# Eight experts on 32-column matmul tiles: one slot shape of 96 tokens, unsplit float32, and a ring of 21 weight slabs

## The chip, the cores and the metric

One core of a Trainium2 chip runs the whole program. The metric is the time of one execution on the device in microseconds; the kernel before was timed three times and its median counts. The profile is one further execution.

## The reference

A two-layer trunk over 256 tokens of width 1024, in float32. Each layer has a mixer with three branches (stick-breaking attention, gated linear attention, cross-attention to a memory of 256 rows) and a feed-forward part. Layer 0 has a dense SwiGLU; layer 1, the last, has a mixture of eight SwiGLU experts, and it is this part that the change rewrites:

```
def swiglu(h, w_gate_up, w_down):
    gt, up = jnp.split(h @ w_gate_up, 2, axis=-1)
    return (jax.nn.silu(gt) * up) @ w_down

def moe_swiglu(h, w_router, w_gate_up, w_down):
    t = h.reshape(-1, dm)
    logits = (t @ w_router).astype(jnp.float32)
    top_val, top_idx = lax.top_k(logits, TOP_K)
    top_w = jax.nn.softmax(top_val, axis=-1)
    combine = jnp.sum(jax.nn.one_hot(top_idx, N_EXPERTS, dtype=jnp.float32) * top_w[..., None], axis=1)
    y = jnp.zeros_like(t)
    for e in range(N_EXPERTS):
        y = y + combine[:, e:e + 1] * swiglu(t, w_gate_up[e], w_down[e])
```

There are 8 experts, each token goes to 2 of them, and an expert's hidden width is 3584. One expert's weights are 1024 x 7168 and 3584 x 1024 in float32, 44 MB, and 352 MB for all eight. 256 tokens times 2 choices are 512 rows of work, 64 for an expert on average.

## The kernel before

**The trunk.** Weights come in slabs of 128 x 1024 (512 KB) through five buffers `w_raw`, loaded on SyncE's queue (L580). ScalarE rounds each slab to fp32r as `w_hi` (L884), VectorE takes the rest as `w_lo` (L1325), and TensorE multiplies in three passes, high by high, high by low and low by high (`passes`, L2092 to L2094). `PRE` is the number of trunk slabs.

**Routing.** After the last trunk product TensorE computes the logits (L2082), VectorE finds the two strongest experts of each token and a running position within each expert, and a 0/1 matrix `sel` picks the tokens of the first expert. TensorE multiplies `hn` by `sel` (L2221 in the trace, since a helper `mm` issues all float32 products) and gets that expert's tokens, turned, in PSUM.

**Slots.** Experts are handled in slots, one after another. A slot of the wide kind holds up to 128 tokens, a slot of the few kind up to 64. Slots 0, 3 and 6 are wide, slots 1, 2, 4 and 5 few (`FEW_AT`), and the loop from slot 7 on runs wide slots; up to four spare slots take the tokens that an expert's own slot can't hold. SyncE, TensorE, ScalarE and VectorE each have their own program for a slot and meet over semaphores.

**One slot.** Its weights are 42 slabs of 128 x 2048 (1 MB, L601). The hidden width is cut into four steps, of 1024, 1024, 1024 and 512. A step has `block(0, s)` (gate, 4 slabs, in the last step 2), `block(1, s)` (up, as many) and `down(s)` (4 slabs, in the last step 2). Between them `turn_hidden` turns the hidden values by TensorE transposes. TensorE also does in each slot: the scatter of the output of the slot before (after `block(0, 0)`), the turning of `sel` (`turn_choice`), finding the next slot's token numbers (`find_tokens`), which GpSimd then fetches, and turning the fetched tokens (`turn_tokens_of_next`). Its order of these is written out by hand.

**The two kinds.** A wide slot splits every slab: ScalarE writes `exp_hi` (L1185, ring of 6), VectorE `exp_lo` (L1764), and TensorE does three fp32r passes of 512 columns with a stationary operand of 128 tokens. A few slot doesn't split: TensorE multiplies float32 as it lies, with 64 tokens as the stationary operand, and gives the two halves of the weight columns to two 64-column halves of its array ("lanes"), with the outputs on partitions 0 to 63 and 64 to 127. Each float32 `mm` appears in the trace as two MATMUL records and two LDWEIGHTS records.

**The ring.** Loaded slabs have 14 places (`EXP_RAW`). SyncE issues the first expert load only after all trunk loads and a wait for the last merge; seven places lie over memory that the trunk has done with by then. A place is loaded again when TensorE has used it (`slab_used`).

**The end.** After the last slot (`down_by_columns`), ScalarE and VectorE split the output by halves, TensorE scatters it, VectorE adds it to `xs`, and SyncE stores two halves by columns.

Of the kernel before, what the change touches and what calls it, by code (L numbers as in the profile page):

```python
# [5 lines left out]
F32 = mybir.dt.float32  # L6
# [3 lines left out]
ALU = mybir.AluOpType  # L10
# [30 lines left out]
EXP_RAW, EXP_RING, LATE = 14, 6, 1  # L41
# [13 lines left out]
HT = DM // P  # L55
HT_END = STEP[-1][1] // P
assert EXP_SLABS % EXP_RAW == 0
assert EXP_SLABS % EXP_RING == 0


def few_before(i):

    return sum(FEW_AT[:i]) if type(i) is int else FEW_SLOTS


def is_few(i):
    return i < len(FEW_AT) and FEW_AT[i]

# [9 lines left out]
CAP, FEW = P, P // 2  # L78
FEW_AT = (False, True, True, False, True, True, False)
FEW_SLOTS = sum(FEW_AT)  # L80
OVER = 4
SLOTS = EXPERTS + OVER
OVER_FROM = EXPERTS - 1
# [83 lines left out]
def trunk(nc, x_in, mem_in, mix_norm_g, w_in, sb_q_g, sb_k_g, gla_a_up, gla_a_b, gla_o_g, ca_q_g,  # L167
# [10 lines left out]
    with ExitStack() as ctx:  # L178
# [28 lines left out]
        with ExitStack() as trunk_only:  # L207
# [6 lines left out]
            gqk = early("gqk", [P, NT, BW])  # L214
            gv = early("gv", [P, NT, BW])
            gr = early("gr", [P, NT, BW])
            cqT = early("cqT", [P, CA_HEADS, SEQ])
            ckT = early("ckT", [P, CA_HEADS, MEM])
            cv = early("cv", [P, NT, BW])
            scr = early("scr", [P, 5120])  # L220
# [4 lines left out]
            tok = early("tok", [P, NT, BW])  # L225
            sq = early("sq", [P, NT, BW])
            gain = early("gain", [P, DM])
            hn = early("hn", [P, NT, DM])
            xt0 = early("xt0", [P, 2, KT, SEQ], F32R)
            r1 = early("r1", [P, 8192], F32R)  # L230
# [4 lines left out]
        with nc.sbuf_tensor("exp_raw_a", [P, 10, EXP_SLAB], F32) as exp_raw_a:  # L235
            pass
        exp_lo_a = sb("exp_lo_a", [P, 10, EXP_SLAB], F32R)
        hs = sb("hs", [P, DM])
        exp_hi = sb("exp_hi", [P, EXP_RING, EXP_SLAB], F32R)
        xf = sb("xf", [P, KT, FEW])  # L240
        yf = sb("yf", [P, BW])
        with nc.sbuf_tensor("exp_raw_b", [P, 4, EXP_SLAB], F32) as exp_raw_b:
            pass
        exp_lo_b = sb("exp_lo_b", [P, 4, EXP_SLAB], F32R)
        xg = sb("xg", [P, 2, KT, P], F32R)
        with nc.sbuf_tensor("route_x", [P, NT, KT, P], F32) as route_x:
            pass
        with nc.sbuf_tensor("y_whole", [P, DM], F32) as y_whole:
            pass
        with nc.sbuf_tensor("hf", [P, 2, BW], F32) as hf:  # L250
            pass
        hts = sb("hts", [P, 2, HT, P], F32R)
        with nc.sbuf_tensor("xg_tok", [P, DM], F32) as xg_tok:
            pass
        hts_end = sb("hts_end", [P, 2, HT_END, P], F32R)
        sel = sb("sel", [P, NT, P])
        selT = sb("selT", [P, SEQ], F32R)
        small = sb("small", [P, 1024])
        ysp = hts[:, :, :, :].rearrange("p s k c -> p s (k c)")
# [34 lines left out]
        iota_c, iota_few = rev_tri, cum_tri  # L294

        def sm(a, *dims):
# [11 lines left out]
        iota_e = sm(96, E)  # L308
        w1, w2, wd = sm(104, NT), sm(106, NT), sm(108, NT)
        over, oidx, ozero = sm(112, E), sm(120, E), sm(128, E)  # L310
        order = sm(140, OVER)
        slotf = sm(144, 1 + SLOTS)


        slot_pos, slot_comb = sm(576, NT, SLOTS + 1), sm(608, NT, SLOTS + 1)
        count, key, rank, cap, few = (sm(240 + 8 * i, E) for i in range(5))
        rank_of_slot, base = sm(280, E), sm(288, OVER)
        pos, comb = sm(296, NT, E), sm(312, NT, E)
        ahead_of = sm(328, E, E)
        mk, mtmp = sm(640, SLOTS, E), sm(768, SLOTS, E)  # L320
# [42 lines left out]
        gathered, xg_hi, xg_lo, selt_turned, selt_ready = (sem(n) for n in (  # L363
            "gathered", "xg_hi", "xg_lo", "selt_turned", "selt_ready"))
        e_silu, e_h, e_turned, e_hi, e_lo, y_hi, y_lo, scattered, added = (sem(n) for n in (
            "e_silu", "e_h", "e_turned", "e_hi", "e_lo", "y_hi", "y_lo", "scattered", "added"))
        stored, y_half, tail_scattered = (sem(n) for n in ("stored", "y_half", "tail_scattered"))
# [3 lines left out]
        def split_number(i, j):  # L371

            return i * EXP_SLABS + (PRE + j + 1 - few_before(i) * EXP_SLABS)

        def lo_number(i, s):

            return i * STEPS + (s + 1 - few_before(i) * STEPS)

        def ring_use(i, j):

            ago = few_before(i) - few_before(wide_before(i)) if j < EXP_RING else 0
            return i * EXP_SLABS + (PRE + j - EXP_RING + 1 - ago * EXP_SLABS)

        def wide_before(i):

            if type(i) is not int:
                return len(FEW_AT) - 1
            return max([n for n in range(i) if not FEW_AT[n]], default=0)

        def in_lanes(a, lane):  # L390

            return a[lane * FEW:(lane + 1) * FEW]

        def few_hidden(s):
            return hf[:, s % 2, :].rearrange("p (a c) -> p a c", c=P)

        def few_turned(s):
            return ps[:, BW:2 * BW].rearrange("p (a c) -> p a c", c=P)

        def few_tiles(s):  # L400
            return STEP[s][1] // (2 * P)
# [7 lines left out]
        def stacked(s):  # L409
# [4 lines left out]
        exp_slots, exp_lo = (  # L414
            [a[:, n, :] for n in range(7)] + [b[:, 3, :]] + [a[:, n, :] for n in (8, 9, 7)]
            + [b[:, n, :] for n in (1, 2, 0)]
            for a, b in ((exp_raw_a, exp_raw_b), (exp_lo_a, exp_lo_b)))
        W_RAW_SLOT, GATES_SLOT, XT_SLOT, HN_SLOT = 8, 10, 11, 13
        assert len(exp_slots) == EXP_RAW
# [144 lines left out]
        def _(sp):  # L564
# [3 lines left out]
            sp.dma_start(hn[:, 1, :], memory_in[:, 1, :]).then_inc(first_tile[1], 16)  # L568
            for s, src in enumerate(flat):
# [12 lines left out]
            def expert_slabs(e, i):  # L582
                gate_up = moe_gate_up[0].rearrange("e (k p) n -> e p k n", p=P)
                down = moe_down[0].rearrange("e (k p) n -> e p k n", p=P)
                j = 0

                def load(src, n):
                    nonlocal j
                    if not is_first(i) or j >= EXP_RAW:
                        sp.wait_ge(slab_used, i * EXP_SLABS + (PRE + j - EXP_RAW + 1))  # L590
                    if j == W_RAW_SLOT:
                        sp.wait_ge(lo_ready, PRE)
                    if j == GATES_SLOT:
                        sp.wait_ge(norm_done, NT * (3 * LAYERS))
                    if j == XT_SLOT:
                        sp.wait_ge(slab_used, PRE)
                    if j == HN_SLOT:
                        sp.wait_ge(gathered, 2)
                        sp.wait_ge(h_stored, 16)
                    dst = exp_slots[j % EXP_RAW].rearrange("p (k n) -> p k n", k=n)  # L600
                    sp.dma_start(dst, src).then_inc(more_ready[j % EXP_RAW], 16)  # L601
                    j += 1

                def cols(c, w):
                    n = EXP_SLAB // w
                    for k in range(0, KT, n):
                        load(gate_up[bass.ds(e, 1), :, k:k + n, c:c + w]
                             .rearrange("e p k n -> p (e k) n"), n)

                def rows(s):  # L610
                    c, w = STEP[s]
                    n = EXP_SLAB // DM
                    for k in range(c // P, (c + w) // P, n):
# [3 lines left out]
                for s, (c, w) in enumerate(STEP):  # L617
                    cols(c, w)
                    cols(D_EXP + c, w)
                    if s > 0:  # L620
                        rows(s - 1)
# [2077 lines left out]
```

## Time and profile before

| what | value |
|---|---|
| median of three executions | 1647.04 us (1646.48 to 1647.10) |
| the profiled execution | 1647.49 us |
| its span from first to last instruction | 1645.7 us |
| TensorE busy | 1561.1 us, 95% of the span |
| VectorE, ScalarE busy | 914.6 us, 781.8 us |
| moved by DMA | 484.84 MB, mean 295 GB/s |

The span is what the profiler saw between the first and the last instruction; the execution's own time is 1.8 us longer. The second view of the page cuts the span into 40 slices of 41.1 us. Busy time of TensorE is a sum over records that overlap by their pipeline; the distance between the starts of successive records is the better price of one.

### The profile page before, as it was taken

What the parts mean: (1) busy time and instruction counts of PE and PEld (TensorE: products, weight loads), DVE (VectorE), ACT (ScalarE), POOL (GpSimd) and SP (SyncE); (2) the same over time, 40 slices, a digit from 0 to 9 for tenths busy, and PEclk for the clock granted to TensorE, in tenths of its full rate; (3) what the DMA queues carried; (4) which work ended last, traced back from release to release, by engine and by line L of the source; (5) the groups of instructions that cost most, each with busy time, mean ns of one, the idle gap of its engine ahead of it and who ended that gap; (6) DMA issues with size and microseconds to landing.
All of it is one profiled execution on the core that took longest, in us unless ns stands there. A gap on an engine that the chain in (4) does not pass through costs nothing.

```text
span 1645.7 us, 19379 instructions
## 1 busy us (share of the span) xinstructions
PE 1561.1 (95%) x7486; PEld 1120.7 (68%) x7486; DVE 914.6 (56%) x789; ACT 781.8 (48%) x768; POOL 123.9 (8%) x126
## 2 busy tenths in 40 slices
PE   8999999999999999999999987799998877999998
PEld 6787887888888888887883322388732223888887
DVE  5755667555666556669961000299410001998985
ACT  5557554544555575557750000287400002877773
POOL 4211000000012110010400000002000000020000
PEclk9999999999999999999999999999999999999999
DMA  7555454756565545489999999999999999999990
GB/s 270 179 161 162 146 157 155 245 182 191 166 205 180 155 154 159 154 308 393 366 374 400 404 409 409 404 409 403 409 409 403 409 409 404 409 403 409 406 387 31
DMA packets 161651, 484.84 MB, mean 295 GB/s; under 512 B 13024, under 2 KB 15136, under 8 KB 161568
## 3 DMA queue, kind: packets, MB, share of 16 engines
q1 hardware_dynamic: 158512, 474.68, 78.2%
q0 software_dynamic: 3056, 8.99, 1.5%
q8 instruction: 60, 0.98, 0.2%
q14 instruction: 23, 0.19, 0.0%
HBM read 481.53 MB, written 2.10 MB: 294 GB/s over the span
## 4 chain that ended last, share of the span: by engine, by line
PE 75%; SPq 11%; DMA 8%; DVE 3%; POOL 2%; issue 1%; ACT 0%; DVEq 0%; POOLq 0%
PE pa L2092 18%; PE pa L2094 17%; PE pa L2093 17%; SPq L601 10%; DMA exp_raw_a<-in_moe_w_gate_up 7%; PE ps L2221 5%; PE pa L2221 4%; PE ps L2092 3%; PE ps L2094 3%; PE ps L2093 3%; DMA exp_raw_a<-in_moe_w_down 1%; DVE w_lo L1325 1%; DMA w_raw<-in_w_mem_kv 1%; PE ps L2529 1%; POOL hrs L743 1%
## 5 line engine op out<-in xcount | busy, mean ns | idle before, releaser
L1325 DVE TENSOR_TENSOR w_lo<-w_raw,w_hi 128x1024 fp32r<-128x1024 f32 x226 | 274.2, 1231 | 122.0 <-ACT w_hi L884 113.0
L884 ACT ACTIVATE w_hi<-w_raw 128x1024 fp32r<-128x1024 f32 (+1 forms) x228 | 237.0, 1054 | 146.8 <-PE pa L2094 145.4
L1764 DVE TENSOR_TENSOR exp_lo_a<-exp_raw_a,exp_hi 128x2048 fp32r<-128x2048 f32 x120 | 270.2, 2288 | 38.5 <-ACT exp_hi L1185 38.2
L1185 ACT ACTIVATE exp_hi<-exp_raw_a 128x2048 fp32r<-128x2048 f32 x120 | 228.1, 1918 | 75.2 <-DMA exp_raw_a<-in_moe_w_gate_up 34.9
L2092 PE MATMUL pa<-w_hi,r 128*128 128x512 f32 x600 | 239.7, 399 | 1.9 <-DVE r L1360 1.8
L2094 PE MATMUL pa<-w_hi,r 128*128 128x512 f32 x600 | 234.0, 390 | 0.0
L2093 PE MATMUL pa<-w_lo,r 128*128 128x512 f32 x600 | 233.9, 390 | 0.0
L2092 PE MATMUL pa<-exp_hi,xg 128*128 128x512 f32 x448 | 177.9, 397 | 11.6 <-DVE exp_lo_a L1764 11.2
L2094 PE MATMUL pa<-exp_hi,xg 128*128 128x512 f32 x448 | 175.5, 392 | 0.0
L1954 DVE TENSOR_TENSOR hs<-pa,hs 128x512 f32<-128x512 f32 (+1 forms) x16 | 10.0, 625 | 272.6 <-PE pa L2221 272.6
L2221 PE MATMUL pa<-exp_raw_a,xf 128*64 128x512 f32 (+1 forms) x704 | 142.4, 541 | 20.1 <-DMA exp_raw_a<-in_moe_w_gate_up 19.9
L2092 PEld LDWEIGHTS pa<-w_hi,r 128*128 128x128 f32 x600 | 112.6, 188 | 29.2 <-issue 3.2
L1278 ACT ACTIVATE hs<-pa 128x512 f32<-128x512 f32 (+1 forms) x16 | 8.7, 544 | 256.7 <-PE pa L2221 256.7
L2094 PEld LDWEIGHTS pa<-w_hi,r 128*128 128x128 f32 x600 | 112.6, 188 | 24.2
L2093 PEld LDWEIGHTS pa<-w_lo,r 128*128 128x128 f32 x600 | 112.8, 188 | 21.9
L2092 PE MATMUL pa<-w_hi,xt 128*128 128x512 f32 (+1 forms) x320 | 123.2, 385 | 3.0 <-DVE xt L1360 2.7
L2094 PE MATMUL pa<-w_hi,xt 128*128 128x512 f32 (+1 forms) x320 | 121.3, 379 | 0.0
L2093 PE MATMUL pa<-w_lo,xt 128*128 128x512 f32 (+1 forms) x320 | 121.3, 379 | 0.0
L2221 PEld LDWEIGHTS pa<-exp_raw_a,xf 128*64 128x64 f32 x704 | 46.4, 136 | 108.7 <-issue 59.0
L2093 PE MATMUL pa<-exp_lo_a,xg 128*128 128x512 f32 x304 | 119.5, 393 | 0.0
L1764 DVE TENSOR_TENSOR exp_lo_b<-exp_raw_b,exp_hi 128x2048 fp32r<-128x2048 f32 x48 | 109.2, 2288 | 9.7 <-ACT exp_hi L1185 9.3
L2092 PEld LDWEIGHTS pa<-exp_hi,xg 128*128 128x128 f32 x448 | 84.9, 190 | 32.2 <-issue 14.4
(320 smaller groups left out, 2064.2 us busy)
## 6 DMA issues: line engine op xcount, KB each, us to landing
exp_raw_a<-in_moe_w_gate_up SPq DMA_DIRECT2D x152, 1024.0 KB, 18.3
exp_raw_a<-in_moe_w_down SPq DMA_DIRECT2D x88, 1024.0 KB, 16.5
exp_raw_b<-in_moe_w_gate_up SPq DMA_DIRECT2D x72, 1024.0 KB, 17.9
w_raw<-in_w_in SPq DMA_DIRECT2D x104, 512.0 KB, 4.3
exp_raw_b<-in_moe_w_down SPq DMA_DIRECT2D x24, 1024.0 KB, 16.8
w_raw<-in_ff_w_gate_up SPq DMA_DIRECT2D x44, 512.0 KB, 4.5
w_raw<-in_ff_w_down SPq DMA_DIRECT2D x22, 512.0 KB, 3.4
w_raw<-in_w_mem_kv SPq DMA_DIRECT2D x16, 512.0 KB, 5.2
```

What stands on the lines that cost most here:

```text
L601: sp.dma_start(dst, src).then_inc(more_ready[j % EXP_RAW], 16)
L743: pool.tensor_tensor(dst[:, 0:n], src[:, 0:n], half[:, 0:n], ALU.pow)\
L884: act.activation(dst, raw, ACT.Copy).then_inc(hi_ready, 1)
L1185: act.activation(exp_hi[:, j % EXP_RING, :], exp_slots[j % EXP_RAW], ACT.Copy)\
L1325: dve.tensor_tensor(dst, raw, hi.bitcast(F32), ALU.subtract)\
L1764: dve.tensor_tensor(exp_lo[j % EXP_RAW], exp_slots[j % EXP_RAW], exp_hi[:, j % EXP_RING, :].bitcast(F32), ALU.subtract)\
L1954: dve.tensor_tensor(hs[:, cols], pa[:, DM + s % 2 * BW:DM + s % 2 * BW + w], hs[:, cols], ALU.mult).then_inc(e_h, 1)
L2092: pe.matmul(dst, hi, m_hi, start=first, stop=False)
L2093: pe.matmul(dst, hi, m_lo, start=False, stop=False)
L2094: return pe.matmul(dst, lo, m_hi, start=False, stop=last)
L2221: return pe.matmul(dst, a, b, start=start, stop=stop, skip_group_check=True)
L2529: ins = pe.transpose(dst[:, a * P:(a + 1) * P], hs[:, a * P:(a + 1) * P], ident[:, :])
```

## The change

Every slot, spare ones too, has one shape: 96 tokens in three blocks of 32. For each block and each k the weight columns are dealt to four lanes of 32 columns of the array, each with a quarter of the columns (256, or 128 in the last step), and every product of the expert part is float32 as loaded. ScalarE and VectorE split no expert slab. The scatter works with four row lanes of 32, `sel` is turned by products instead of transposes, and `turn_hidden` has 6 transposes in place of 8 or 4 (3 in the last step). The ring has 21 places; the first 11 loads are issued between the last 20 trunk loads (`EARLY`), each behind a wait for the memory that it overwrites. Up to six spare slots are allowed. Places of trunk buffers in memory are rearranged so that this fits. The end copies the whole output, scatters tile by tile and stores by token tile.

```diff
-EXP_RAW, EXP_RING, LATE = 14, 6, 1
+EXP_RAW = 21
...
+LANE, LANES = 32, 4
+OUT = DM // LANES
...
-CAP, FEW = P, P // 2
-FEW_AT = (False, True, True, False, True, True, False)
-OVER = 4
+WIDE_BLOCKS, FEW_BLOCKS = 3, 3
+CAP, FEW = WIDE_BLOCKS * LANE, FEW_BLOCKS * LANE
+BLOCKS_AT = (3, 3, 3, 3, 3, 3, 3)
+FEW_SLOTS = 0
+OVER = 6
...
+            EARLY = {20: 1, 16: 1, 15: 1, 13: 1, 12: 1, 10: 1, 4: 1, 3: 1, 2: 1, 1: 2}
...
+                    if not is_first(i) or j >= EXP_RAW:
+                        sp.wait_ge(slab_used, i * EXP_SLABS + (PRE + j - EXP_RAW + 1))
+                    elif j == 0:
+                        sp.wait_ge(branch_lo, BRANCHES + 1)
+                    elif j == 1:
+                        sp.wait_ge(branch_lo, BRANCHES + 2)
+                    elif j == 4:
+                        sp.wait_ge(ca_max, LAYERS)
...
+                    elif j == 11:
+                        sp.wait_ge(lo_ready, PRE)
+                    elif j == 13:
+                        sp.wait_ge(slab_used, PRE)
...
                 sp.dma_start(dst, src).then_inc(raw_ready[s % RAW], 16)
+                for _ in range(EARLY.get(PRE - s, 0)):
+                    next(first_slabs)
...
-            sp.wait_ge(merge_step, NT * BRANCHES * LAYERS)
-            expert_slabs(0, 0)
...
-            act.wait_ge(slab_used, PRE)
-            expert_split(0, 0, 1)
             act.wait_ge(taken["rows"], residual("out", LAYERS - 1, 1))
             square(xs, 1)
-            expert_split(0, 0, 4)
...
+            def output(n, blocks):
+                act.wait_ge(slab_used, n * EXP_SLABS + PRE)
+                act.activation(yf[:, 0:blocks * OUT], ps[:, 0:blocks * OUT], ACT.Copy)\
+                    .then_inc(y_ready, 1)
...
+            def scatter(n, t, blocks, bank, at):
+                for b in range(blocks):
+                    for g in range(LANES):
+                        c = g * BW + at
+                        ins = mm(bank[:, c:c + OUT], lane(selT, g)[:, b, t * P:(t + 1) * P],
+                                 lane(yf, g)[:, b * OUT:(b + 1) * OUT], b == 0 and at == 0,
+                                 b == blocks - 1)
...
+            def turn_choice(i, blocks):
...
+                for b in range(blocks):
+                    for t in range(NT):
+                        for g in range(LANES):
+                            at = DM + b * SEQ + t * P
+                            ins = mm(lane(ps, g)[:, at:at + P], sel[:, t, b * LANE:(b + 1) * LANE],
+                                     ident[:, :], t == 0 and b % 2 == 0, True)
...
                 def block(bank, s):
...
-                        pe.wait_ge(lo_ready, split_number(i, j))
+                        pe.wait_ge(more_ready[j % EXP_RAW], slab_ready(i, j))
...
-                            for c in range(0, w, BW):
-                                ins = terms(pa[:, bank * DM + c:bank * DM + c + BW], xg, k,
-                                            slice(kk * w + c, kk * w + c + BW), k == 0, k == KT - 1)
+                            for b in range(blocks):
+                                at = bank * DM + b * wide
+                                for g in range(LANES):
+                                    c = kk * w + g * wide
+                                    ins = mm(lane(pa, g)[:, at:at + wide],
+                                             xf[:, k, b * LANE:(b + 1) * LANE],
+                                             exp_slots[j % EXP_RAW][:, c:c + wide],
+                                             k == 0 and b * wide % BW == 0, k == KT - 1)
...
                 def turn_hidden(s):
                     pe.wait_ge(e_h, i * STEPS + (s + 1))
-                    dst = ps[:, DM:2 * DM] if s < STEPS - 1 else pa[:, BW:2 * BW]
-                    for a in range(STEP[s][1] // P):
-                        ins = pe.transpose(dst[:, a * P:(a + 1) * P], hs[:, a * P:(a + 1) * P],
+                    for m in range(blocks * hidden_tiles(s)):
+                        ins = pe.transpose(turned_hidden(s)[:, m, :], hs[:, m * P:(m + 1) * P],
                                            ident[:, :])
...
                 def down(s, part):
...
+                            for b in range(blocks):
+                                for g in range(LANES):
+                                    c = kk * DM + g * OUT
+                                    ins = mm(lane(ps, g)[:, b * OUT:(b + 1) * OUT],
+                                             hf[:, s % 2, b * tiles + a, h * LANE:(h + 1) * LANE],
+                                             exp_slots[j % EXP_RAW][:, c:c + OUT],
```

## Rows read from the trace of the kernel before

**Rows 1.** The page's first two views: busy time, then 40 slices of the span.
```profile
PE 1561.1 (95%) x7486; PEld 1120.7 (68%) x7486; DVE 914.6 (56%) x789; ACT 781.8 (48%) x768; POOL 123.9 (8%) x126
...
DMA  7555454756565545489999999999999999999990
```

**Rows 2.** Stretches, slots 0, 1 and 7: length, busy per engine, PEclk, DMA, GB/s.
```profile
743.60:866.00 122.40, 120.22 (x552) 99.06 (x552) 105.56 (x92) 81.26 (x52) 17.68 (x1) 1.00 0.99 379
866.00:949.50 83.50, 81.48 (x404) 29.74 (x401) 5.95 (x10) 6.39 (x12) 1.01 (x1) 1.00 1.03 402
...
1518.00:1638.20 120.20, 120.20 (x553) 99.94 (x552) 99.74 (x55) 79.09 (x49) 2.22 (x1) 1.00 0.74 288
```

**Rows 3.** Timeline of TensorE, slots 1 to 2: start, length, work, records, idle before.
```profile
865.68 7.09 PE L2221 MATMUL pa<-exp_raw_a,xf 128*64 128x512 f32 x32
872.70 3.70 PE L2221 MATMUL ps<-y_whole,selT 128*128 128x512 f32 x8
876.33 5.37 PE L2221 MATMUL pa<-exp_raw_a,xf 128*64 128x512 f32 x24
...
898.34 0.61 PE L2221 MATMUL ps<-token_no,sel 128*128 128x2 f32 x4
898.88 7.09 PE L2221 MATMUL ps<-exp_raw_a,hf 128*64 128x512 f32 x32
...
927.13 3.62 PE L2221 MATMUL pa<-exp_raw_a,xf 128*64 128x256 f32 x32
930.69 0.66 PE L2629 MATMUL ps<-ident,hs 128*128 128x128 f32 x4
931.27 1.95 PE L2221 MATMUL pa<-exp_raw_a,xf 128*64 128x256 f32 x16
...
952.29 1.94 PE L2221 MATMUL pa<-exp_raw_a,xf 128*64 128x512 f32 x8 [0.83 <-DMA exp_raw_a<-in_moe_w_gate_up]
954.84 1.94 PE L2221 MATMUL pa<-exp_raw_a,xf 128*64 128x512 f32 x8 [0.61 <-DMA exp_raw_a<-in_moe_w_gate_up]
```

**Rows 4.** Timeline, weight loads: a float32 product on the whole array, then on two lanes.
```profile
873.67 0.19 PEld L2221 LDWEIGHTS ps<-y_whole,selT 128*128 128x128 f32 x1 [0.24 <-issue]
874.10 0.19 PEld L2221 LDWEIGHTS ps<-y_whole,selT 128*128 128x128 f32 x1 [0.24 <-issue]
...
902.36 0.14 PEld L2221 LDWEIGHTS ps<-exp_raw_a,hf 128*64 128x64 f32 x2 [0.28 <-issue]
...
902.79 0.14 PEld L2221 LDWEIGHTS ps<-exp_raw_a,hf 128*64 128x64 f32 x2 [0.29 <-issue]
```

**Rows 5.** Timeline of TensorE in the trunk: a 32-column product, then 64x64 tiles.
```profile
117.78 2.07 PE L2127 MATMUL pa<-r,w_hi 128*32 128x256 f32 x16
...
177.76 1.09 PE L2221 MATMUL ps<-gv,scr 64*64 64x128 f32 x24
```

**Rows 6.** Timeline of TensorE, from slot 2 to slot 3.
```profile
1063.46 0.76 PE L2092 MATMUL pa<-exp_hi,xg 128*128 128x512 f32 x1 [4.99 <-DVE exp_lo_a L1764]
```

**Rows 7.** The page's groups, the trunk's split on ScalarE.
```profile
L884 ACT ACTIVATE w_hi<-w_raw 128x1024 fp32r<-128x1024 f32 (+1 forms) x228 | 237.0, 1054 | 146.8 <-PE pa L2094 145.4
```

**Rows 8.** Timeline of TensorE: the first record of slot 0.
```profile
743.73 0.48 PE L2092 MATMUL pa<-exp_hi,xg 128*128 128x512 f32 x1
```

**Rows 9.** Timeline after the last expert product: ScalarE and VectorE.
```profile
1638.27 0.60 ACT L1300 ACTIVATE hts<-ps 128x512 fp32r<-128x512 f32 x1 [2.12 <-PE ps L2094]
...
1641.01 1.41 DVE L1981 SCALAR_TENSOR_TENSOR xs<-ps,small,xs 128x512 f32<-128x512 f32 x2 [0.16 <-PE ps L2221]
```

**Rows 10.** Groups by line: adds to the residual, a 128-column product; busy us, mean ns.
```profile
L1868 DVE SCALAR_TENSOR_TENSOR xs<-ps,small,xs 128x1024 f32<-128x1024 f32 x14 | 17.5, 1279 | 78.4 <-PE ps L2221 78.4
...
L2221 PE MATMUL ps<-gv,scr 128*128 128x128 f32 x32 | 3.9, 275 | 0.0
```

**Rows 11.** Instruction fetches, then the largest of four groups of expert loads.
```profile
q8 instruction: 60, 0.98, 0.2%
...
exp_raw_a<-in_moe_w_gate_up SPq DMA_DIRECT2D x152, 1024.0 KB, 18.3
```

More of the change, by code:

```diff
@@ L390, in in_lanes @@
[L390 to L401, printed above, removed]
+        gathered, x_act, x_dve, selt_turned, selt_ready = (sem(n) for n in (
+            "gathered", "x_act", "x_dve", "selt_turned", "selt_ready"))
@@ L580, in _ @@
                 sp.dma_start(dst, src).then_inc(raw_ready[s % RAW], 16)
[L582 to L613, printed above, removed]
-                        load(down[bass.ds(e, 1), :, k:k + n, :].rearrange("e p k n -> p (e k) n"),
-                             n)
[L617 to L621, printed above, removed]
-                rows(STEPS - 1)
-            sp.wait_ge(merge_step, NT * BRANCHES * LAYERS)
-            expert_slabs(0, 0)
+                for _ in range(EARLY.get(PRE - s, 0)):
+                    next(first_slabs)
+            for _ in first_slabs:
+                pass
             sp.wait_ge(r_table, 1)
@@ L1216, in expert @@
[L1216 to L1232 removed]
+            act.wait_ge(h_stored, 16)
@@ L1286, in expert_few @@
-                hidden_whole(STEPS - 1)
-            expert(0, False, True)
+                tokens_left(i + 3, blocks_next)
+                hidden(STEPS - 1)
+            expert(0, blocks_of(0), 0, blocks_of(1))
             act.wait_ge(r_table, 1)
             slots = act.value_load(slot_i[0:1, 0:1], min_val=EXPERTS, max_val=SLOTS)
-            for i in range(1, len(FEW_AT)):
-                (expert_few if FEW_AT[i] else expert)(i, FEW_AT[i - 1], is_few(i + 1))
-            with act.Fori(len(FEW_AT), slots) as i:
-                expert(i, False, False)
@@ L1295, in _ @@
-            for c in range(0, DM, BW):
-                if c == 0:
-                    act.wait_ge(y_half, slots)
-                else:
-                    act.wait_ge(slab_used, slots * EXP_SLABS + PRE)
-                act.activation(ysp[:, 0, c:c + BW], ps[:, c:c + BW], ACT.Copy).then_inc(y_hi, 1)
+            for i in range(1, len(BLOCKS_AT)):
+                expert(i, blocks_of(i), blocks_of(i - 1), blocks_of(i + 1))
+            with act.Fori(len(BLOCKS_AT), slots) as i:
+                expert(i, FEW_BLOCKS, FEW_BLOCKS, FEW_BLOCKS)
@@ L1303, in _ @@
+            output(slots, FEW_BLOCKS)
         @block.vector
@@ L1815, in slot_tables @@
                 link(dve.tensor_scalar(cap, few, float(FEW - CAP), float(CAP), ALU.mult, ALU.add))
-                link(dve.tensor_tensor(over, count, cap, ALU.is_gt))
+                link(dve.tensor_tensor(excess, count, cap, ALU.subtract))
+                link(dve.tensor_scalar(over, excess, 0.0, None, ALU.is_gt))
+                for n in range(1, -(-(SEQ - FEW) // FEW)):
+                    link(dve.scalar_tensor_tensor(out=over, in0=excess, scalar=float(n * FEW),
+                                                  in1=over, op0=ALU.is_gt, op1=ALU.add))
                 link(dve.tensor_tensor_scan(oidx, over, ozero, 0.0, ALU.add, ALU.add))
@@ L2665, in expert_few @@
                 down(STEPS - 1, range(DN[STEPS - 1]))
[L2667 to L2669 removed]
+            expert(0, blocks_of(0), 0)
             pe.wait_ge(r_table, 1)
             slots = pe.value_load(slot_i[0:1, 0:1], min_val=EXPERTS, max_val=SLOTS)
[L2672 to L2675 removed]
@@ L2676, in _ @@
-            scatter_tail(slots)
+            for i in range(1, len(BLOCKS_AT)):
+                expert(i, blocks_of(i), blocks_of(i - 1))
+            with pe.Fori(len(BLOCKS_AT), slots) as i:
+                expert(i, FEW_BLOCKS, FEW_BLOCKS)
+            pe.wait_ge(x_act, slots + 1)
+            pe.wait_ge(x_dve, slots + 1)
+            pe.wait_ge(selt_ready, slots)
+            pe.wait_ge(y_ready, slots)
+            for t, bank in enumerate((ps, pa)):
+                scatter(slots, t, FEW_BLOCKS, bank, 0).then_inc(tail_scattered, 1)
```

643 lines of the change are left out of this document (193 added, 450 removed).

## The prediction

> **What bounds the kernel now.** I began with the page's slices. TensorE is busy in nearly all of them, which looks like one bound, but the DMA row shows two halves: it stands at 4 to 7 in the first 17 slices and at 9 from the 19th on [rows 1]. So the trunk runs on TensorE alone, and the expert part has two candidates.
>
> The stretches by slot tell them apart. Slot 0, a wide one, takes 122.4 us with TensorE busy for 120.2, and slot 7, also wide, 120.2 of 120.2: these are set by TensorE's three passes. Slot 1, a few one, takes 83.5 us at 402 GB/s [rows 2]. It runs ahead on what the ring had stored. Towards slot 2 each group of eight records ends in a wait for a load, and groups start 2.55 us apart (952.29, 954.84), which is the price of one 1 MB slab for DMA [rows 3]. A slot of 42 slabs costs DMA 42 x 2.55 = 107 us. So the few slots wait for DMA and the wide ones do not. There is a third, smaller cost: slot 3, a wide one, begins after an idle time of 5 us, most of it for the splitters, and its first record lasts 0.76 us where slot 0's lasted 0.48, so the wait costs clock too [rows 6, 8].
>
> From slot 0's first record at 743.73 [rows 8] to slot 7's end at 1638.2 [rows 2] the eight slots take 894.5 us, 111.8 each. That is the number to beat. DMA alone would take 107 a slot, so this is near its floor.
>
> **What the change must not do, and doesn't.** A spare slot would cost a whole slot. The 336 expert loads (four groups, of which one stands in [rows 11]) are 8 x 42, so none runs now. The reference's router on its drawn inputs gives 68, 64, 59, 66, 56, 68, 62 and 69 tokens: all under 96, again 8 slots.
>
> **The price of a slab.** A slab is 2 x 1024 columns. Per k of 128 rows there are 3 blocks x 4 lanes = 12 products of 256 columns, so 24 products and 48 MATMUL records a slab. What does a record cost, and how many run together?
>
> - One product on the whole array: records of 512 columns start 0.43 us apart (873.67, 874.10). On two lanes a pair starts every 0.43 us (902.36, 902.79) [rows 4]. Two lanes thus give exactly twice the work.
> - At 256 columns, 32 records on two lanes take 930.69 - 927.13 = 3.56 us; 16 pairs are 0.216 us each once 0.1 for the change of kind at the end is taken off [rows 3].
> - Four tiles of 64x64: 24 records of 128 columns span 1.09 us [rows 5]. One lasts 0.275 [rows 10], so they start within 0.82 us. One at a time at 0.109 (half of 0.216, rounded up) they would need 2.5. So more than two run at once on average. But they are two by two in rows and columns; four column tiles, with four different streams over all 128 rows, the trace doesn't show.
> - A narrow stationary operand doesn't make a record shorter: 16 records of 128x32 by 256 columns span 2.07 us [rows 5], 0.112 each once the last one's 0.28 is taken off. Slot 7's 504 passes of 512 columns take 120.2 us, 0.238 each at most [rows 2]: half the columns, half the time, whatever the width.
>
> I take four lanes as fully concurrent: the two-lane case loses nothing, and the 64x64 case shows more than two. Then a slab costs 48 / 4 x 0.216 = 2.59 us. In the last step's four gate and up slabs the records have 128 columns, 96 of them: 96 / 4 x 0.109 = 2.62. A slot's slabs come to 38 x 2.59 + 4 x 2.62 = 108.8 us. The bounds: from below DMA's 2.55; from above two lanes at a time, 5.18 us a slab.
>
> This is the core of the case. A wide slot stays about where it is, at 120 us with all its extras. A few slot's slabs cost TensorE 4 pairs x 0.43 = 1.72, so 42 x 1.72 = 72 us, and now 109. Work on TensorE in four slots grows by 37 us each, of which only the wait for DMA, up to 107, is free.
>
> **What TensorE does between slabs.** These add in full, because now nothing waits for DMA that could cover them.
>
> - Scatter. Now 8 records take 876.33 - 872.70 = 3.63, 0.2 more than 8 x 0.43, and the 32 before them 872.70 - 865.68 = 7.02, 0.15 more than 16 x 0.43 [rows 3], so the changes of kind cost 0.35. New: 2 tiles x 3 blocks, four row lanes at once, two records each: 12 x 0.216 + 0.35 = 2.9.
> - `turn_choice`: 6 groups x 2 records of 128 columns x 0.109 + 0.1 = 1.4 (same lane shape as the slabs, so hardly a change).
> - `turn_hidden`: four transposes take 931.27 - 930.69 = 0.58, 0.14 more than 4 x 0.109, and the records before them ran 0.1 over [rows 3], so 0.3 for the changes, rounded up. Three times 6: 2.9.
> - `find_tokens` as before, 898.88 - 898.34 = 0.54 [rows 3], with its change 0.7.
> - The 8 turned tokens and the last 3 hidden tiles together: 11 x 0.109 + 0.3 = 1.5.
>
> Sum 9.4, so a slot is 118.2 us. The 0.3 for a change of kind appears in the trace as the excess around every transpose group. The Trainium skill says the same (TensorEngine Tiling (Array Packing), Key Properties): a change of tiling mode drains the engine. By it an estimate would keep this term, and by the trace it is 7 changes x 0.3, 2 us a slot.
>
> **The copies and the adds.** ScalarE and VectorE lose 4 x 42 = 168 splits each. What they keep (copies of 768 columns, products, one add of 1.28 us per tile, [rows 10]) lies under blocks of 10 us. `slot_tables` is no longer spread out, but stands ahead of the first `e_h` under 8 slabs, 21 us. Slot 0 has 37 VectorE instructions more than slot 7 and 5.8 us more work [rows 2], so about 6 us, which is what it would cost without that cover. Nothing queued behind it is wanted earlier.
>
> **The loads.** DMA needs 107 us a slot and TensorE 118, so after the first fill the 21 places stay full, and the number of places earns nothing. Early loads: the 11 first loads go out between trunk loads. In the trunk ScalarE's split waited 145.4 us in all for TensorE to free `w_hi`, out of 146.8, so hardly for a load [rows 7]. A 1 MB load ahead of a trunk load delays it by 2.6 us, which this slack hides; I add nothing, and up to 3 us for the last four, where two lie close. SyncE's waits (`branch_lo`, `ca_max`, `slab_used`) hold the trunk loads behind them; all name things that happen before the slab then loaded is wanted. The gain is nil too: slot 0 starts when routing is done, not when its slab lands. ScalarE's two splits ahead of `square` disappear, but the two strongest are found only after TensorE's logits. I leave the start at 743.7.
>
> Instruction fetches grow: 60 packets of 16 KB now [rows 11], and some 25,000 more instructions are 100 more packets, 1.6 MB, 4 us of DMA that now has 11 us a slot to spare.
>
> **The end.** Last record, copy of 768 columns (0.60 for 512 [rows 9], so 0.8), 6 records 1.3 + 0.3, add 1.28 + 0.1, second add 1.28, and the store as now, 1645.7 - 1642.4 = 3.3 [rows 2, 9]. With waits 8.7, against 7.5 now.
>
> **The sum.** 743.7 + 8 x 118.2 - 2.9 (no scatter in slot 0) = 1686.4. With the end 1695.1. The execution's time lies 1.8 above the span: 1696.9. The median is 0.45 below the profiled execution (1647.04 against 1647.49): 1696.5 us, 3.0% slower.
>
> **Rivals.**
>
> - *Four lanes give less than four.* Four column lanes need four streams over the same rows. For it: no row has four. Against: two streams lose nothing [rows 4]. If only three lanes' worth comes, a slab is 3.45, 336 x 0.86 = 290 us more, 1986 us; two lanes' worth gives 1696 + 336 x 2.59 = 2567. Chance 0.09. Each 1% lost costs 8.7 us.
>   The Trainium skill (TensorE: Matmul & The Clock Gate, Part 3, Measured speedup) gives 3.07 for four row tiles and 2.38 for three column tiles. An estimate by its four-tile figure is a slab of 2.59 x 4 / 3.07 = 3.37, 262 us more, about 1959. Rows 4 disagree with any such loss for two lanes in a long run.
> - *The issue of instructions binds in the last step.* The 64x64 burst puts 48 instructions (24 records, 24 weight loads) into 0.82 us, 17 ns each [rows 5, 10]. A slab of 24 products is 96 instructions, 1.6 us, covered; one of 48 products is 192, 3.3 us in place of 2.62. Over 32 slabs 22 us: 1718. The burst need not be issue-bound, so this is an upper price. Chance 0.09.
> - *The other side: TensorE does not bind, because a 32-column record costs less than a 64-column one.* Place: every slab. It decides for the change once a slab is under 2.59 - 50 / 336 = 2.44 us. If TensorE fell behind DMA altogether, 315 slabs beyond the ring at 2.55 from 743.7 end at 1547, and with the end some 1570 us. Against it: the 128x32 row [rows 5]. Chance 0.04.
> - *Stalls of the kernel before weigh more than I count.* The change takes away the waits before slots 3 and 6 and their slow clock; this is in the sum already, since I add up from the start. No change at all would need 6 us a slot out of 9.4: 0.02.
>
> **How the numbers follow.** The forecast has 0.76: 1680 (records 1% cheaper, changes at half price: 8.7 + 8) to 1708 (records 1% dearer and 3 us of trunk delay). The range takes in the issue rival with a margin: 1680 to 1735, which leaves out the lost lanes and the other side. What can be told from no change is about 0.2%, 3.3 us. Faster 0.04, same 0.02, slower 0.94.
>
> **What would show it.** A slot of 118 us with TensorE busy and no wait for a load; groups of 48 records in 2.59 us; slot 0 starting at 743 to 744; DMA near 370 GB/s in the expert part; VectorE and ScalarE idle. A slab of 2.55 with waits for DMA would refute the bound; 3.3 or more, the concurrency; trunk products ending later than 731 us, the early loads.

## The result, and the profile after

The changed kernel took 1723.2 us in the median of four runs (1720.9 to 1725.9), the kernel before beside it 1647.1 us: a ratio of 1.046 (interval 1.044 to 1.0481). It is 4.6% slower where 3.0% was forecast, 26.7 us over the point and inside the range of 1680 to 1735, but outside the 1680 to 1708 that had most of the chance. The profiled execution took 1725.9 us with a span of 1724.1.

The page's busy times and slices come first, to be read against [rows 1]; then the chain's shares by engine, the fetches and the costliest expert groups with their idle time.

```profile
PE 1689.7 (98%) x22350; PEld 1230.3 (71%) x22350; DVE 530.0 (31%) x630; ACT 459.9 (27%) x598; POOL 90.2 (5%) x128
...
DMA  7554546656555548699999999999999999999960
...
q8 instruction: 176, 2.88, 0.7%
...
PE 94%; DVE 2%; issue 2%; POOL 1%; DMA 1%; SPq 0%; ACT 0%; DVEq 0%; POOLq 0%
...
L2052 PE MATMUL pa<-exp_raw,xf 128*32 128x256 f32 (+1 forms) x12288 | 601.2, 354 | 17.9 <-issue 17.9
...
L2052 PE MATMUL ps<-exp_raw,hf 128*32 128x256 f32 x5376 | 299.4, 381 | 0.0
```

TensorE is busy 98% of the span with three times the instructions. VectorE and ScalarE are down to 31% and 27% (56% and 48% in [rows 1]), and no wait for an expert load stands in the chain: the bound is the forecast one. But the gate and up products have 17.9 us of idle time that is put down to "issue", which is time in which TensorE waits for nothing that the profile shows. That is nearly all of the chain's 2%.

Next the stretches: slots 0, 1 and 7 (columns as in [rows 2]), and under them the last step's gate and up slabs, first in slot 0 and then in slot 7.

```profile
743.60:866.00 122.40, 118.33 (x2295) 75.77 (x2298) 14.96 (x58) 7.55 (x12) 1.13 (x1) 0.99 1.01 394
866.00:989.80 123.80, 120.57 (x2345) 80.19 (x2341) 8.28 (x13) 6.88 (x11) 1.00 (x1) 0.99 0.96 363
1597.00:1715.40 118.40, 118.29 (x2341) 76.31 (x2333) 8.28 (x13) 6.92 (x12) 0.99 (x1) 1.00 0.56 209
837.50:853.50 16.00, 11.93 (x281) 8.77 (x283) 0.98 (x2) 0.98 (x2) 0.00 (x0) 0.89 0.96 365
1688.10:1699.90 11.80, 11.80 (x382) 10.75 (x374) 0.98 (x2) 0.98 (x2) 0.00 (x0) 1.00 0.02 4
```

Slot 7, from 1597.1 to 1715.3, takes 118.2 us. Slot 1 takes 123.6. The slots end at 866.2, 989.8, 1110.3, 1234.6, 1356.2, 1476.9, 1597.1 and 1715.3 us. Over the forecast (118.2, and 115.3 for slot 0, which has no scatter) they are 6.6, 5.4, 2.3, 6.1, 3.4, 2.5, 2.0 and 0.0 us too long, 28.3 us in all. What slot 7 has that the others lack is an idle DMA: its last slab landed at 1665.9, and in its last step the queues move 4 GB/s instead of 365.

TensorE's timeline shows the place (start, length, work, records, idle time before). First the last step of slot 0, then that of slot 7.

```profile
836.79 0.87 PE L2331 MATMUL ps<-ident,hs 128*128 128x128 f32 x6
837.60 1.29 PE L2052 MATMUL pa<-exp_raw,xf 128*32 128x128 f32 x38
840.46 3.70 PE L2052 MATMUL pa<-exp_raw,xf 128*32 128x128 f32 x128 [1.57 <-issue]
846.66 1.70 PE L2052 MATMUL pa<-exp_raw,xf 128*32 128x128 f32 x25 [2.50 <-issue]
...
1686.65 5.42 PE L2052 MATMUL pa<-exp_raw,xf 128*32 128x128 f32 x192
1692.01 0.87 PE L2331 MATMUL ps<-ident,hs 128*128 128x128 f32 x6
1692.81 5.45 PE L2052 MATMUL pa<-exp_raw,xf 128*32 128x128 f32 x192
```

In slot 7, 192 records (two slabs) run through in 5.45 us. In slot 0 TensorE does exactly 128 records in 3.70 us and stands still for 2.50. 128 MATMUL records have 128 weight loads with them: 256 instructions. That is one fetch packet of 16 KB (2.88 MB in 176 packets): the kernel with step 1 in pieces, shown below, has 6144 more instructions and 24 more packets, 256 for each.

The trace also ties the stops to the packets in time. Packets start at 838.0 and 844.2 us, and TensorE resumes at 840.46 and 846.66. All thirteen stops of the changed kernel end 2.3 to 2.6 us after an instruction packet started; over this kernel and the ten experiments below, 223 of the 225 stops put down to "issue" in the expert part end 2.2 to 2.75 us after one. Outside the last step packets are about 6.9 us apart in every slot, because at 96 instructions in 2.59 us TensorE uses one up in that time. In the last step it uses one up in 3.5 us. There slot 7 gets them 3.5 to 4.4 us apart, while in slots 0 to 6 the packets that end a stop come 4.7 to 7.5 us after the one before.

This also explains why the excess varies. The idle times in the last steps of slots 0 to 6 are 4.1, 3.2, 1.8, 3.8, 2.7, 1.9 and 1.6 us, 19.1 in all. In slots 0, 1 and 3, which each have one stop of 2.0 to 2.5 us, the granted clock fell behind it, to 0.54 between 846 and 849 us, and the 16 or 20 us around these steps have 0.89, 0.91 and 0.92. I estimate its cost from that as 16 x 0.11, 20 x 0.09 and 20 x 0.08, 5.2 us in all. In the other four slots it stayed at 1.00. The remaining 4 us are 0.6 a slot. Records that finish singly where the flow broke off would account for them, which no run shows.

The steps that could be read straight off were the slab and the end. The timeline of slot 1's start, and then that of the end:

```profile
866.00 10.54 PE L2052 MATMUL pa<-exp_raw,xf 128*32 128x256 f32 x192
876.48 2.87 PE L2052 MATMUL ps<-yf,selT 32*128 32x256 f32 x48
879.28 1.07 PE L2052 MATMUL pa<-exp_raw,xf 128*32 128x256 f32 x16
...
1715.36 0.81 ACT L1181 ACTIVATE yf<-ps 128x768 f32<-128x768 f32 x1 [9.98 <-PE ps L2052]
1716.31 1.58 PE L2052 MATMUL ps<-yf,selT 32*128 32x256 f32 x24 [1.02 <-ACT yf L1181]
1718.06 1.28 DVE L1817 SCALAR_TENSOR_TENSOR xs<-ps,small,xs 128x1024 f32<-128x1024 f32 x1 [13.00 <-PE ps L2052]
1719.35 1.28 DVE L1817 SCALAR_TENSOR_TENSOR xs<-pa,small,xs 128x1024 f32<-128x1024 f32 x1
```

192 records of four lanes are four slabs: (876.48 - 866.00) / 4 = 2.62, and 2.59 without the 0.1 to 0.2 of the change of kind behind them. The whole array would take 0.216 x 192 = 41.5 us for them one by one. The scatter occupies 879.28 - 876.48 = 2.80.

### The profile page after: what moved, and what is told of

Same layout as the page of the kernel before. It is cut to its first block, busy times and chain, and to the rows that moved or that the text cites. A ratio compares the mean times of both kernels' runs of the same rounds, so it can differ in the third digit from the quotient of the medians.

```text
span 1724.1 us, 48508 instructions
## 1 busy us (share of the span) xinstructions
PE 1689.7 (98%) x22350; PEld 1230.3 (71%) x22350; DVE 530.0 (31%) x630; ACT 459.9 (27%) x598; POOL 90.2 (5%) x128
## 3 DMA queue, kind: packets, MB, share of 16 engines
q8 instruction: 176, 2.88, 0.7%
## 4 chain that ended last, share of the span: by engine, by line
PE 94%; DVE 2%; issue 2%; POOL 1%; DMA 1%; SPq 0%; ACT 0%; DVEq 0%; POOLq 0%
PE pa L2052 34%; PE ps L2052 23%; PE pa L1923 11%; PE pa L1925 11%; PE pa L1924 11%; PE ps L2331 1%; DVE w_lo L1244 1%; DMA w_raw<-in_w_mem_kv 1%; POOL hrs L739 1%; PE ps L2300 0%; POOL head_gains L668 0%; PE ps L1850 0%; PE ps L2225 0%; PE ps L2046 0%; PE pa L1958 0%
## 5 line engine op out<-in xcount | busy, mean ns | idle before, releaser
L2052 PE MATMUL pa<-exp_raw,xf 128*32 128x256 f32 (+1 forms) x12288 | 601.2, 354 | 17.9 <-issue 17.9
L2052 PEld LDWEIGHTS pa<-exp_raw,xf 128*32 128x32 f32 x12288 | 384.2, 110 | 221.6 <-issue 27.5
L2052 PE MATMUL ps<-exp_raw,hf 128*32 128x256 f32 x5376 | 299.4, 381 | 0.0
L2052 PEld LDWEIGHTS ps<-exp_raw,hf 128*32 128x32 f32 x5376 | 181.0, 111 | 108.0 <-issue 2.9
L1190 ACT ACTIVATE hf<-ps 128x512 f32<-128x512 f32 x24 | 14.3, 597 | 544.7 <-PE ps L2331 544.7
L1784 DVE COPY hf<-ps 128x256 f32<-128x256 f32 x24 | 10.2, 424 | 383.5 <-PE ps L2331 383.5
L1798 DVE TENSOR_TENSOR hs<-pa,hs 128x768 f32<-128x768 f32 (+1 forms) x32 | 27.4, 857 | 288.9 <-PE pa L2052 288.9
L1923 PEld LDWEIGHTS pa<-w_hi,xt 128*128 128x128 f32 x320 | 60.2, 188 | 15.8 <-issue 2.7
L1925 PEld LDWEIGHTS pa<-w_hi,xt 128*128 128x128 f32 x320 | 60.2, 188 | 11.4
L1924 PEld LDWEIGHTS pa<-w_lo,xt 128*128 128x128 f32 x320 | 60.2, 188 | 10.7
L1764 DVE SCALAR_TENSOR_TENSOR xs<-ps,small,xs 128x1024 f32<-128x1024 f32 x14 | 17.3, 1279 | 164.4 <-PE ps L2052 164.4
```

The source lines that it names most:

```text
L1190: act.activation(hf[:, s % 2, 0:m, :], turned_hidden(s)[:, 0:m, :], ACT.Copy)\
L1764: dve.scalar_tensor_tensor(out=xs_lane[:, t], in0=by_lane[:, :, t, :], scalar=slot_comb[:, t, column(i)], in1=xs_lane[:, t], op0=ALU.mult, ...
L1784: dve.tensor_copy(hf[:, s % 2, 4:2 * blocks, :], turned_hidden(s)[:, 4:2 * blocks, :]).then_inc(e_dve, 1)
L1798: dve.tensor_tensor(hs[:, 0:w], pa[:, DM:DM + w], hs[:, 0:w], ALU.mult)\
L1923: pe.matmul(dst, hi, m_hi, start=first, stop=False)
L1924: pe.matmul(dst, hi, m_lo, start=False, stop=False)
```

## The experiments

The forecast's own account lacked 28 us in the last step, and DMA's load was the visible difference between slots. My theory was now that TensorE waits for its own instructions: their fetches come late beside the slab loads, and 192 instructions a slab need a packet every 3.5 us, which they don't get. The rival was something of the products themselves (the short records, banks, an issue limit).

**Slab loads cut to an eighth, everything else alike.**

```diff
+ if not is_first(i):
+     dst, src = dst[:, 0:1, 0:256], src[:, 0:1, 0:256]
```

> The changed kernel, but from slot 1 on each slab load moves an eighth of its bytes (128 KB instead of 1 MB), so the weights of slots 1 to 7 are mostly old ones and the output is not the reference's. Theory: what the forecast lacks (26.7 us) is TensorE waiting for its own instructions in the last step of slots 0 to 6, because the fetches of 16 KB queue behind the slab loads. With DMA nearly idle these waits vanish and the time is 1697 to 1700 us. Rival: TensorE can't issue 192 instructions in 2.6 us whatever DMA does; then nothing changes, 1721 to 1726 us.

It took 1698.4 us (1698.2 to 1698.6), a ratio of 1.0307 (1.0289 to 1.0324). Slots 1 to 5 lose their stalls, as the stretch from 866 to 1480 us shows, and so does slot 0, whose last step already runs while few bytes move:

```profile
743.60:866.00 122.40, 122.40 (x2401) 79.19 (x2404) 14.97 (x58) 8.37 (x13) 1.14 (x1) 1.00 0.66 254
866.00:1480.00 614.00, 614.00 (x12141) 397.45 (x12137) 45.35 (x70) 36.04 (x57) 4.96 (x5) 1.00 0.18 53
837.50:849.00 11.50, 11.50 (x299) 9.02 (x296) 0.98 (x2) 0.98 (x2) 0.00 (x0) 1.00 0.17 50
```

Each slot after slot 0 is 118.1 us, and the time is within 1.9 us of the forecast's 1696.5. So the sum of TensorE's work was right and what was missing comes with DMA's load, not with the short records: these run here in 2.62 a slab.

**More instructions for the same work.** The gate and up products of step 1 go in two pieces of 128 columns each, with full loads; then the same with the small loads.

```diff
+ part = P if s == 1 else wide
+ for a in range(0, wide, part):
-     ins = mm(lane(pa, g)[:, at:at + wide], ...)
+     ins = mm(lane(pa, g)[:, at + a:at + a + part], ...)
```

> The changed kernel, but in step 1 the gate and up products of 256 columns are two of 128, so eight more slabs of each slot have 192 instructions instead of 96, with the same arithmetic. Priced by the records alone this adds 8 x 0.03 us a slot, 2 us in all: 1725 us; that is what is expected if the stalls belong to something else in the last step. Theory of the fetches: eight dense slabs are 1536 instructions, 6 fetches, which came at best 6 us apart under load where 3.5 are needed; 8 to 14 us a slot more, so 1785 to 1835 us, with TensorE idle in step 1 of slots 0 to 7.

> Both edits at once: small loads from slot 1 on (an eighth of each slab, so the output is not the reference's) and half pieces in step 1. Theory of the fetches: with DMA nearly idle even 12 dense slabs a slot find their instructions in time; 1698 us of the run with small loads plus 2 to 6 for the pieces, and a few more for slot 0, whose loads are whole: 1700 to 1712 us. Rival: TensorE can't issue or fetch at that rate for long in any case; then a good part of the 62 us that the half pieces cost stays, over 1730 us.

With full loads it took 1785.2 us (1784.4 to 1789.5), ratio 1.0832 (1.0814 to 1.085), 62.0 us over the change as made. That is the lowest end of what was expected with 6 us as the shortest distance between packets; the changed kernel's trace also has 4.7. First the instructions and fetch packets of the changed kernel and of this one, then the timeline of step 1 in slot 0, which now has the pattern that only the last step had:

```profile
span 1724.1 us, 48508 instructions
q8 instruction: 176, 2.88, 0.7%
...
span 1787.7 us, 54652 instructions
q8 instruction: 200, 3.28, 0.7%
...
766.43 3.72 PE L2052 MATMUL pa<-exp_raw,xf 128*32 128x128 f32 x127
772.01 3.75 PE L2052 MATMUL pa<-exp_raw,xf 128*32 128x128 f32 x128 [1.87 <-issue]
778.21 5.27 PE L2052 MATMUL pa<-exp_raw,xf 128*32 128x128 f32 x128 [2.45 <-issue]
```

With small loads it took 1712.3 us (1711.3 to 1712.9), ratio 1.0392 (1.0376 to 1.0408): 13.9 us over the small loads alone. In the profiled executions slot 0, whose loads are whole, grows by 10.3 us (115.4 to 125.7) and slots 1 to 7 together by 3.9, to 118.5 to 119.4 us each. The same added instructions cost 62 us under full loads and 14 where only slot 0 has them. So the number of instructions alone does not do it, and DMA's load alone does not either: in the changed kernel only the dense step stalls under it. It is the two together. The second result is 0.3 us above the end of its expectation.

**Fourteen places, no early loads.**

```diff
- EXP_RAW = 21
+ EXP_RAW, PLACED = 14, 21
- EARLY = {20: 1, 16: 1, 15: 1, 13: 1, 12: 1, 10: 1, 4: 1, 3: 1, 2: 1, 1: 2}
+ EARLY = {}
```

> The changed kernel with a ring of 14 places and no load issued among the trunk loads: the first one follows the last trunk load. Forecast's step: TensorE is the bound, so neither the 21 places nor the early loads earn anything: 1721 to 1726 us, slot 0 starting within 1 us of where it did. Rival: the early loads or the deeper ring hide something, and without them TensorE waits for loads in slot 0: some 5 to 20 us more.

It took 1722.5 us (1720.4 to 1724.2), ratio 1.0451 (1.0434 to 1.0469): the same as the change. Slot 0's first record starts at 744.38, against 744.34. While TensorE bounds, the deeper ring and the early loads are worth nothing, and they cost nothing.

**The order of the lanes.** Three products of one lane (one per block) in a row, then the next lane, instead of one product of each lane in turn.

```diff
- for b in range(blocks):
-     for g in range(LANES):
+ for g in range(LANES):
+     for b in range(blocks):
```

> The changed kernel with the loops over blocks and lanes exchanged in the gate and up products: three products in a row go to the same lane of 32 columns. Theory: each column tile works through its own products, and which tile the next instruction names matters little within a dozen or so: 1721 to 1730 us. Rival: lanes overlap only where neighbouring instructions name different ones; then the 28 gate and up slabs of a slot cost up to twice as much, over 1900 us.

Here my theory fell: 1988.6 us (1987.9 to 1989.1), ratio 1.2068 (1.205 to 1.2087). Slots are 154.6 us. Gate and up slabs of 256 columns take 3.9 us (four in 1143.62 - 1127.92 = 15.7), the down slabs, whose order I left, still 2.59. So four lanes give 4 x 2.59 / 3.9 = 2.7 when three neighbours name the same lane. The first rival of the prediction had three lanes' worth at 3.45 a slab and 1986 us. The time nearly meets it because 28 slabs at about 3.9 and 14 at 2.59 average 3.46; but it is the order of the instructions that decides. Four down slabs and four gate or up slabs from the timeline, then the stretch of all eight slots:

```profile
1117.54 10.57 PE L2052 MATMUL ps<-exp_raw,hf 128*32 128x256 f32 x192
1127.92 15.77 PE L2052 MATMUL pa<-exp_raw,xf 128*32 128x256 f32 x192
1143.62 0.87 PE L2331 MATMUL ps<-ident,hs 128*128 128x128 f32 x6
...
743.00:1976.00 1233.00, 1233.00 (x18633) 867.73 (x18635) 72.94 (x149) 55.70 (x89) 8.06 (x8) 1.00 0.79 278
```

TensorE never idles in it. In the last step 192 instructions take about 4.0 us instead of 2.62, and with DMA at 0.79 the fetches keep up.

**Two blocks where two are enough.** If a slot of three blocks is 11 us over DMA's 107 and a slot of two about 26 under it (2/3 x 108.8 + 8.5 = 81), a mixture should come to DMA's floor. Four slots have at most 64 tokens. In the first try slot 7 has two blocks and scatters slot 6's output by two as well, so that slot 6's third block, 5 tokens, is left out.

```diff
- BLOCKS_AT = (3, 3, 3, 3, 3, 3, 3)
+ BLOCKS_AT = (3, 2, 2, 3, 2, 3, 3)
- RANK_OF_SLOT = (0, 1, 2, 3, 4, 5, 6, 7)
+ RANK_OF_SLOT = (0, 1, 2, 5, 3, 6, 7, 4)
```

> The changed kernel with slots 1, 2, 4 and 7 of two blocks (64 tokens, for the four lightest experts of those that may be light) and slots 0, 3, 5 and 6 of three. Theory: a two-block slot costs TensorE 2/3 x 108.8 + 8.5 = 81 us, DMA 107; 4 x 118 + 4 x 81 = 796 us of TensorE against 858 of DMA, so DMA is the bound, it never stops, and the end follows the last load: 17 slabs landed when slot 0 starts, 319 more at 2.555 us from 744 is 1559, plus the last slabs and the end, 1575 us (1568 to 1592). Rival, if lanes or fetches cost more under load than in the all-three kernel: 1600 us or more.

> The kernel of the two-and-three run in another order: slots 0, 2, 3 and 5 have three blocks, slots 1, 4, 6 and 7 two, so that the slot ahead of the loop and the slots in it are of one kind and no part of an output is lost in the hand-over. Theory: TensorE's work (some 800 us) lies under the loads, DMA never stops from slot 0 to the last load, and the pace is the 2.65 to 2.70 us a slab that the two-and-three run had; the order of the slots changes nothing: 1608 to 1622 us, some 2% faster than the kernel before. Rival: with two light slots at the end or two heavy ones in a row the ring fills or empties at another time and DMA stands still for some of it: over 1625 us.

The first took 1614.8 us (1613.7 to 1616.0), ratio 0.9801 (0.9784 to 0.9817); the 1575 expected was missed by 40. The second, with the blocks (3, 2, 3, 3, 2, 3, 2) and two in the last slot, which computes everything, took 1614.7 us (1612.8 to 1617.8), ratio 0.9805 (0.9791 to 0.9818). It is about 2% faster than the kernel before. Its stretch from 866 us to the last load, and TensorE's timeline late in it:

```profile
866.00:1602.00 736.00, 686.20 (x13232) 437.97 (x13227) 48.64 (x79) 42.11 (x76) 6.94 (x7) 1.00 1.01 398
```

```profile
1492.68 1.93 PE L2052 MATMUL pa<-exp_raw,xf 128*32 128x256 f32 x32 [0.62 <-DMA exp_raw<-in_moe_w_gate_up]
1495.24 1.93 PE L2052 MATMUL pa<-exp_raw,xf 128*32 128x256 f32 x32 [0.63 <-DMA exp_raw<-in_moe_w_gate_up]
1497.79 1.93 PE L2052 MATMUL pa<-exp_raw,xf 128*32 128x256 f32 x32 [0.62 <-DMA exp_raw<-in_moe_w_gate_up]
```

Slabs are 2.55 us apart here, as in [rows 3], but DMA is full from 743 us on and the last load still lands only at 1600.8. Between 870 and 1480 us slabs land every 2.675 us on average. In the first try it is 2.68, and that is the miss: the expectation priced the 319 slabs that were still to land at 2.555, and 319 x 0.125 is 40 us.

**The same mixture without early loads.**

> The mixed kernel with the 21 places but no load issued among the trunk loads. Theory: where DMA is the bound, slabs that have landed early are worth their DMA time; 17 had landed when slot 0 began against 11 or 12 in the run with late loads, so 5 x 2.6 = 13 us more, less what the full ring at the end of slot 0 takes back: 1616 to 1630 us. Rival: the ring fills in slot 0 anyway, then nothing: within 3 us of the mixed kernel.

1622.3 us (1620.8 to 1622.7), ratio 0.9844 (0.9831 to 0.9858), 7.6 us slower than with them. The part of the change that was worth nothing where TensorE bounds is worth 7.6 us where DMA does.

**How near is DMA's floor, and do fetches still count there?** In the first of two kernels the third block's gate, up and down products are left out in every slot; in the second, all gate and up products go in pieces of 128 columns besides.

```diff
- for b in range(blocks):
+ for b in range(2):
```

> The changed kernel, but the gate, up and down products of the third block are left out in every slot (tokens 65 to 96 of a slot get wrong outputs), all else stays. TensorE's slabs fall to two thirds, 1.73 us, and a slot to 82 us, well under the loads. Theory: this is the floor that DMA sets for any mix of blocks; it lands slabs at 2.62 to 2.68 us on average (2.63 in the kernel before, 2.67 in the mixed one, both between 870 and 1480 us), 17 have landed when slot 0 starts, so the last one lands at 744 + 319 x 2.65 = 1589 and the time is 1585 to 1612 us. Rival: slabs could land at their bare 2.55 us if nothing held them back: 1570 us.

> The run with the third block left out, and all gate and up products in pieces of 128 columns: 28 slabs of a slot have 128 instructions instead of 64, at TensorE's same pace of 1.75 us, so that only the number of instructions and their fetches change (some 50 more fetches in all). Theory: in TensorE the denser stream stalls for fetches, but under the cover of the loads; the fetches take DMA's time, at the 0.15 us each by which the mixed and the before runs differ: 5 to 15 us more than the run without the halving. Rival: the stalls come out from under the loads, 20 to 80 us more; or fetches cost the loads nothing and the two runs agree within 3 us.

The first took 1609.0 us (1608.8 to 1609.1), ratio 0.9762 (0.9746 to 0.9778). With a third of TensorE's expert products gone it is 5.8 us under the mixture: TensorE costs no more than that in it. The second took 1661.4 us (1660.7 to 1663.8), ratio 1.0086 (1.0069 to 1.0103). I had expected 5 to 15 us for the added instructions, since TensorE has room; it was 52.5, as the rival said. The same stretch, first without and then with the halved pieces, and the largest wait of the second (total, count, longest):

```profile
866.00:1480.00 614.00, 494.10 (x8840) 285.57 (x8836) 44.36 (x70) 37.55 (x61) 4.96 (x5) 0.99 1.02 402
```

```profile
866.00:1480.00 614.00, 495.26 (x12692) 416.83 (x12688) 45.86 (x71) 36.53 (x58) 4.95 (x5) 0.95 1.01 391
...
PE pa L2052 <- issue: 147.5, 85, 3.0
```

TensorE is busy for as long, 494 and 495 us, but with 44% more instructions. Slots are 113 us on average and have 18.6 fetches, 6.1 us each, and TensorE stops for "issue" 97 times in them: with the DMA queues full throughout, that is the pace at which fetches came. The all-three kernel, with 18.4 packets in a slot of 118, 6.4 us each, needs just less than this on average and much more in its dense step.

## Why the prediction was right and where it missed

- *The bound.* Right. TensorE sets every slot, loads are never waited for, and VectorE and ScalarE are idle for most of the time.
- *The price of a slab, and four lanes.* Right: 2.59 forecast and measured, 2.62 in the last step wherever the instructions are there. (38 x 2.59 + 4 x 2.62 is 108.9, not 108.8; that is 0.8 us in all.) The concurrency was argued from two lanes and a 64x64 burst, which was thin. It held because the code names the lanes in turn, on which the prediction says nothing; with that order changed in two thirds of the slabs the time is 1988.6 us. That it held was in part luck. Of the figure of the Trainium skill (TensorE: Matmul & The Clock Gate, Part 3, Measured speedup), 3.07 for four row tiles, the trace shows no sign here: four column lanes gave 4.0 in this order and 2.7 in the other, and the scatter's four row lanes did 48 x 0.216 = 10.4 us of records in 2.80, 3.7 with the changes of kind.
- *Between slabs.* Right in the sum, 9.4. In the trace the scatter's slab is 2.94 us longer than a plain one (forecast 2.9), the choice 1.31 (1.4), each group of hidden tiles 0.94 (0.97), `find_tokens` 0.67 (0.7), tokens and last tiles 1.49 (1.5). Slot 7 is 118.2 us.
- *Copies, adds, `slot_tables`, the loads.* Right, they stay hidden; the trunk's products end at 730.95 us, not after the 731 that would have refuted the early loads. The start was 744.34 instead of 743.73, the end 8.8 instead of 8.7: 0.7 us together.
- *Instruction fetches.* This is the step that failed. The prediction put them at "4 us of DMA that now has 11 us a slot to spare". The number of packets was near (116 more, for 100), and their bytes cost little. But the prediction asked only what the packets cost DMA, not when TensorE would get them: beside the loads the packets of the dense step came 4.7 to 7.5 us apart, while 192 instructions a slab use one up in 3.5. It cost 28.3 us of the profiled execution: 19.1 idle, an estimated 5.2 by the clock that fell behind the longer stalls, and 4 whose cause is open. Forecast 1696.9 for this execution, plus 28.3 and 0.7, is 1725.9, as it was.
- *The issue rival.* It had the right place (the last step), the right cause in outline (192 instructions a slab) and nearly the right time, 1718, but not the mechanism: as slot 7 and the small loads show, TensorE itself takes these instructions at 2.62 us a slab. By issue alone the loss would have been there in slot 7 too. The range reached 1735 only because it took in this rival, whose chance was 0.09. So the time lies in the range by a price whose mechanism was wrong, and that is luck; the forecast's own 1680 to 1708 missed it.

What stays open: why fetches come 6 us apart beside full loads. A packet's own transfer takes 1.0 us in the median, with whole loads and with small ones, so the time passes before it starts. That it queues behind slab loads fits all runs, but no row shows the queue. The all-three kernel with its last step cut in 256-column pieces, which would need another layout of that step, was not tried.

## What to carry to other kernels

When work is cut into more and smaller instructions, count the instructions per microsecond of the densest stretch, not only the bytes of their fetches: with the queues full 256 instructions, weight loads among them, came about every 6 us, and a stretch that uses them faster stalls although every named resource has room. Where two engines or queues are nearly level (here TensorE at 118 and DMA at 107 us a slot), give each unit of work only the size it needs: blocks of 2 and 3 mixed gave 0.98 where all 3 gave 1.046. A ring or an early load can be judged only beside the resource that bounds: the same lines were worth 0 here and 7.6 us there.

## What the runs showed of the hardware

- Four 128x32 column lanes in float32 run fully at the same time (48 records of 256 columns in 2.59 us) if neighbouring products name different lanes, and 2.7 at a time (3.9 us) with three of one lane in a row.
- Short stops in the middle of dense work cost clock as well. In the changed kernel the three slots with a stop of 2.0 to 2.5 us show a lower granted clock behind it (0.54 over 3 us in slot 0), the four with 1.8 us or less don't; in the kernel with step 1 in pieces the 6.5 us behind the stop of 2.45 stand at 0.74.
- TensorE's instructions come in packets of 256 (6144 more for 24 packets more). With all loads at full size and the queues full they came 6.2 us apart in the median; with an idle DMA, 3.5 to 4.4 in a step that uses one up in 3.5. 223 of 225 stops ended 2.2 to 2.75 us after a packet started.
- Single slabs of 1 MB land 2.55 us apart, but over 600 us with full queues the average was 2.63 to 2.69.
